# Local attention with the probabilities divided before they are turned, and its output taken turned

## The chip, the cores and the metric

The program runs on one core of a Trainium2 chip. Its time is the device time of one execution in microseconds (us); for the kernel before, three runs gave 4851.37, 4846.79 and 4844.91 us, median 4846.79. The engines of the core work at the same time, each through its own list of instructions in order: TensorE (PE in the profile, its weight loads PEld), VectorE (DVE), ScalarE (ACT), GpSimd (POOL) and SyncE (SP, which here starts transfers).

## What is computed

The program is two transformer-like blocks. The change lies in the first one's local attention and in the place where its result is used:

```python
def latent_window_attention(q, k, v, kc, vc, sink):        # blocks of 128 queries, 8 query heads, 2 key/value heads
    s_loc = einsum('bnqgrd,bnkgd->bngrqk', qb, kb) * scale  # own block and both neighbours, |i - j| <= 128
    s_ctx = einsum('bnqgrd,bcgd->bngrqc', qb, kc) * scale   # 256 context keys
    s_loc = where(valid, s_loc, -inf)
    p = softmax(concatenate([s_loc, s_ctx, s_sink], axis=-1), axis=-1)
    return einsum(p_loc, vb) + einsum(p_ctx, vc)            # ya, 1024 x 512

def merge_branches(ya, yr, gate_logits, w_branch_attn, w_branch_rwkv, w_out):
    return (ga * (ya @ w_branch_attn) + gr * (yr @ w_branch_rwkv)) @ w_out
```

## The kernel before

The program is a row of stages with a barrier behind each. The stage of the change is `window_attention`. It has 32 steps u, one for each of the 8 blocks n of 128 queries and each m of 0 to 3; a step does two query heads, m (with key/value head 0, "head 0" below) and m + 4 (with key/value head 1, "head 1"). A head has 512 key columns in the first and last block (2 local tiles of 128 and 2 of context) and 640 in the other six (24 of the 32 steps). The order on each engine is written out by hand.

The parts of a step:

- `scores(u)` on PE: queries times keys into the PSUM tile pS, which has two buffers, u % 2. It waits until both copies of step u - 2 have read the buffer (`copied_a`, `copied_v`).
- `maxima(u)` on DVE: adds the window mask in PSUM (L1245, or L1248 where there are two local tiles), reduces to the row maximum (L1252), and forms the bias nm (L1254) and the sink's exponent shift (L1255).
- `exps(u)` on ACT: two exponentials from PSUM to the SBUF tile prob, each with its row sum (L1206), then that of the sink (L1208, which signals `rested`).
- `turn(u)` on PE: eight or ten transposes of prob through the identity back into the same buffer of pS (L1158).
- `copy(u)`: the turned probabilities go from pS to probT in SBUF, tiles 0 to 5 on ACT (L1216, L1220), the last four on DVE (L1261).
- `weigh(u)` on PE: probT as weights, the values v as the 64 columns that move (L1173), into the PSUM tile pO; queries are then on the partitions.
- `outputs(u)` on DVE: sum plus sink, its reciprocal (L1268, L1269), and pO times that into out (L1271).
- once per block, `turn_out` on PE (four transposes of out, L1180) and `copy_out` on DVE (L1279) into yT, in which the later stages read the result.

The orders of the loops are, for each u: PE turn(u), weigh(u - 1), scores(u + 2), and turn_out behind each fourth; ACT exps(u), copy(u); DVE copy(u), outputs(u - 1), copy_out behind each fourth, maxima(u + 2). Ahead of the loop stand scores(0), scores(1), maxima(0) and maxima(1). POOL only splits a block of weights for the next stage (`ahead.split`, a cast and a subtraction of 128x1024) at the start, and SP loads the mask, the sink and those weights.

`merge_branches` is a stage far behind; it multiplies the attention's result, which has been in DRAM meanwhile, with column blocks m of `w_branch_attn`. SP loads block m of both branch matrices while block m - 2 is done; the first block is loaded ahead by `BranchAhead`, one stage earlier.

## Time and profile before

| | |
|---|---|
| median of three runs | 4846.79 us |
| profiled execution, its span (the page gives no other time for it) | 4847.7 us |
| PE busy | 4373.6 us, 90% |
| PE weight loads busy | 3433.8 us, 71% |
| DVE busy | 2090.7 us, 43% |
| ACT busy | 1367.4 us, 28% |
| POOL busy | 1059.3 us, 22% |

Busy is the time in which at least one instruction of the engine ran. The window attention stage runs from about 365 us to 538 us of the span; its lines are a small part of the list of groups on the page, so it has to be read from the timeline of that stretch. "PEclk" in the view of windows is the clock that TensorE was granted: 1.00 is 2.4 GHz, 0.50 is 1.2 GHz.

### The profile page before, as it was taken

The numbers are of one execution on the slowest core, as the hardware profiler recorded it, in microseconds if no ns is written. First come the engines' busy times: TensorE is split into PE (matmuls) and PEld (weight loads), VectorE is DVE, ScalarE is ACT, GpSimd is POOL, SyncE is SP. The second block draws the span as 40 slices with busy tenths as digits, with TensorE's granted clock in tenths as the row PEclk, the third lists the DMA queues.
The fourth block names the chain that finished last, engine by engine and source line by source line (L and its number), as shares of the span: only waits on it lengthen the run. The fifth ranks groups of instructions, "written<-read, shape, count | busy, mean of one in ns | idle before, by whom it ended". The sixth has DMA issues, their size and how long they took to land. (4 is left out here: it accounts for less than half of the span.)

```text
span 4847.7 us, 89240 instructions
## 1 busy us (share of the span) xinstructions
PE 4373.6 (90%) x39266; PEld 3433.8 (71%) x39266; DVE 2090.7 (43%) x3010; ACT 1367.4 (28%) x2034; POOL 1059.3 (22%) x756
## 2 busy tenths in 40 slices
PE   6998996999998989999989889997999788996997
PEld 3878885999894468888867657764776574774775
DVE  2027545444444233323422244426665414434886
ACT  2114213222221110000012133324665212322774
POOL 2310123444432123333322010021221211010211
PEclk9999997999999999999999899998999888998998
DMA  7310100000007311111131000037997210002998
GB/s 279 100 49 7 49 23 27 4 4 4 4 4 293 109 35 49 51 48 48 48 108 32 29 20 1 18 126 276 304 301 235 84 33 23 1 27 109 345 375 287
DMA packets 322593, 480.30 MB, mean 99 GB/s; under 512 B 43665, under 2 KB 201322, under 8 KB 313042
## 3 DMA queue, kind: packets, MB, share of 16 engines
q1 hardware_dynamic: 301778, 399.61, 24.0%
q0 software_dynamic: 17024, 63.11, 4.6%
q10 hardware_dynamic: 3456, 12.58, 0.7%
q8 instruction: 276, 4.52, 0.4%
q14 instruction: 59, 0.48, 0.0%
HBM read 420.71 MB, written 54.53 MB: 98 GB/s over the span
## 5 line engine op out<-in xcount | busy, mean ns | idle before, releaser
L3919 DVE TENSOR_TENSOR l_experts_lo<-l_raw_room,l_experts_hi 128x1024 fp32r<-128x1024 f32 x256 | 300.0, 1219 | 59.0 <-ACT l_experts_hi L3852 58.5
L3852 ACT ACTIVATE l_experts_hi<-l_raw_room 128x1024 fp32r<-128x1024 f32 x256 | 256.0, 1058 | 63.8 <-PEq L3458 28.6
L185 PE MATMUL mlp_ps<-h_hi,mlp_w_hi 128*128 128x512 f32 x512 | 200.8, 392 | 9.1 <-DVE h_lo L595 9.1
L185 PE MATMUL mlp_ps<-h_lo,mlp_w_hi 128*128 128x512 f32 x512 | 199.9, 391 | 0.0
L185 PE MATMUL mlp_ps<-h_hi,mlp_w_lo 128*128 128x512 f32 x512 | 199.9, 390 | 0.0
L1812 POOL TENSOR_TENSOR rec_lv<-rec_ab,rec_masks 128x512 f32<-128x512 f32 x120 | 145.2, 1227 | 246.2 <-DVE rec_ab L1729 159.4
L1748 DVE TENSOR_TENSOR rec_x<-rec_x,rec_all_ps 128x1024 f32<-128x1024 f32 (+1 forms) x100 | 111.4, 1114 | 196.8 <-PE rec_all_ps L1530 196.8
L2393 ACT ACTIVATE mlp_hid_hi<-mlp_pos 128x1024 f32 x32 | 34.0, 1062 | 569.3 <-DVE mlp_pos L2403 569.3
L160 POOL CAST mlp_w_hi<-mlp_w 128x1024 fp32r<-128x1024 f32 x64 | 66.8, 1043 | 497.2 <-issue 228.0
L185 PE MATMUL mlp_ps<-mlp_hid_hi,mlp_w_hi 128*128 128x512 f32 x448 | 174.3, 389 | 0.0
L185 PE MATMUL mlp_ps<-mlp_hid_lo,mlp_w_hi 128*128 128x512 f32 x448 | 174.3, 389 | 0.0
L185 PE MATMUL mlp_ps<-mlp_hid_hi,mlp_w_lo 128*128 128x512 f32 x448 | 174.3, 389 | 0.0
L2159 DVE SCALAR_TENSOR_TENSOR xT<-mlp_ps,mod,xT 128x1024 f32 x32 | 41.1, 1283 | 288.6 <-PE mlp_ps L185 268.7
L3919 DVE TENSOR_TENSOR l_experts_lo<-l_experts_raw_down,l_experts_hi 128x1024 fp32r<-128x1024 f32 x128 | 150.9, 1220 | 22.7 <-ACT l_experts_hi L3852 20.9
L3293 DVE TENSOR_REDUCE l_att_lead<-l_att_pS 128x1 f32<-128x1024 f32 x64 | 78.0, 1219 | 181.1 <-PE l_att_pS L3228 181.1
L3276 ACT ACTIVATE l_att_prob<-l_att_pS,l_att_nmax 128x1280 f32<-128x1280 f32 x64 | 84.9, 1327 | 251.8 <-DVE l_att_nmax L3297 251.8
L162 POOL TENSOR_TENSOR mlp_w_lo<-mlp_w,mlp_w_hi 128x1024 fp32r<-128x1024 f32 x64 | 153.7, 2402 | 5.1
L3249 PEld LDWEIGHTS l_att_pO<-l_v,l_att_probT 128*128 128x128 f32 x1280 | 145.3, 192 | 12.2 <-issue 9.9
L3249 PE MATMUL l_att_pO<-l_v,l_att_probT 128*128 128x128 f32 x1280 | 151.4, 278 | 1.8 <-DVE l_mixT L3312 1.8
L3223 PE MATMUL l_att_pS<-l_kn,l_qn 128*128 128x512 f32 (+1 forms) x384 | 147.9, 536 | 4.7 <-PEq L2946 4.7
L3717 POOL DMA_INDIRECT l_experts_xs<-s_h,l_idx x48 | 53.3, 1111 | 430.2 <-PE l_experts_pX L3759 213.8
L1530 PE MATMUL rec_all_ps<-rec_x,rec_lv 64*64 64x64 f32 x3200 | 113.5, 220 | 34.5 <-issue 34.5
(717 smaller groups left out, 11457.8 us busy)
## 6 DMA issues: line engine op xcount, KB each, us to landing
l_raw_room<-in_w_gate_dram SPq DMA_DIRECT2D x128, 512.0 KB, 6.7
l_raw_room<-in_w_up_dram SPq DMA_DIRECT2D x128, 512.0 KB, 8.0
l_experts_raw_down<-in_w_down_dram SPq DMA_DIRECT2D x64, 1024.0 KB, 8.8
rec_out_w_ada<-in_w_ada_dram SPq DMA_DIRECT2D x24, 1024.0 KB, 12.1
mlp_w<-in_w_mlp_up_dram SPq DMA_DIRECT2D x32, 512.0 KB, 3.9
mlp_w<-in_w_mlp_down_dram SPq DMA_DIRECT2D x32, 512.0 KB, 3.8
l_choose_w_ada<-in_w_ada_dram POOLq DMA_DIRECT2D x16, 1024.0 KB, 16.5
l_in_w<-in_w_in_dram SPq DMA_DIRECT2D x18, 512.0 KB, 3.9
```

The costliest lines, as they stand in the source:

```text
L160: nc.gpsimd.tensor_copy(self.hi[b], self.raw[b]).then_inc(self.hi_done[b], 1)
L162: nc.gpsimd.tensor_tensor(self.lo[b], self.raw[b], self.hi[b].bitcast(F32), ALU.subtract).then_inc(self.split_done[b], 1)
L185: mm = self.nc.tensor.matmul(ps[0:rows, c, 0:n], w[b][:, k, 0:rows], x[:, k, t0:t0 + n], start=(k + j == 0), stop=(k == kt - 1 and j == 2))
L1530: mm = nc.tensor.matmul(banks[d][r, bank, j * RCH:(j + 1) * RCH], left(j)[r], right(j)[r], start=(n == 0), stop=(n == len(terms) - 1))
L1748: nc.vector.tensor_tensor(own, own, banks[d][:, 1 + q:3], ALU.subtract).then_inc(dve_done[d], 1)
L1812: nc.gpsimd.tensor_tensor(b["lv"][:, lv % 2], b["ab"][:, :, 0], masks[:, d, lv].unsqueeze(1).to_broadcast([P, 8, RCH]), ALU.mult).then_inc ...
L3223: nc.tensor.matmul(pS[:, j, c:c + w], q_nope[:, 2 * hp + j, t], k_nope[:, 2 * hp + j, k0 + c:k0 + c + w], start=True, stop=False)
L3249: mm = nc.tensor.matmul(pO[:, j, 0:VD], probT[:, j, k], v[:, k0 // P + k, (h + j) * VD:(h + j + 1) * VD], start=(k == 0), stop=(k == nt - 1))
L3276: nc.scalar.activation(prob[:, j], pS[:, j, 0:NK], ACT.Exp, bias=nmax[:, j:j + 1], scale=SC, accum_out=total[:, j:j + 1]).then_inc(sums[j], 1)
L3293: nc.vector.tensor_reduce(lead[:, j:j + 1], pS[:, j, 0:LEAD], AX.X, ALU.max, negate=True)
L3852: nc.scalar.activation(hi[:, q % RING], piece(e, u), ACT.Copy).then_inc(hi_done, 1)
L3919: nc.vector.tensor_tensor(lo[:, q % RING], piece(e, u), hi[:, q % RING].bitcast(F32), ALU.subtract).then_inc(lo_done, 1)
```

## The change

The probabilities are divided by their sum in SBUF, by GpSimd, before they are turned. `outputs` is parted: the sum and its reciprocal become `invert(u)` on DVE, and POOL's `divide(u)` multiplies the two heads of prob by it, in place, one instruction for each head. PE's transposes wait for `divided` and no longer for the exponentials' sums. `weigh` exchanges its operands: the values (128 rows, 64 columns for each head) are the weights, and probT moves, 128 columns at a time; head 0 takes columns 0 to 63 of the array and head 1 columns 64 to 127, in turns. pO then holds the output turned, so `out`, `turn_out` and `copy_out` go, and `outputs(u)` is a plain copy of 128x128 into yT. In yT, tile m now holds heads m and m + 4 instead of two neighbours, so the rows of `w_branch_attn` are loaded in that order, in two transfers of 64 partitions instead of one of 128 (`load_branch`).

The exponentials now run one step ahead: ACT's order is exps(u + 1), copy(u); exps(u) waits for the end of turn(u - 2), as prob has two buffers. DVE's is invert(u + 1), copy(u), outputs(u - 1), maxima(u + 2). POOL does the split behind the first four divisions.

```diff
--- before.py
+++ after.py
@@ -1104,15 +1104,14 @@
         prob, probT = s.sb("prob", [P, 2, 2, 5 * P]), s.sb("probT", [P, 2, 10, P])
         nmax, nm, shift, inv = (s.sb(x, [P, 2, 2]) for x in ("nmax", "nm", "shift", "inv"))
         rest, total = (s.sb(x, [P, 4, 2]) for x in ("rest", "total"))
-        out = s.sb("out", [P, 2, H * HD])
         pS, pO = s.ps("pS", [P, 2, 3 * 512]), s.ps("pO", [P, 2, 512])
-        pY = pO[:, :, P:3 * P].rearrange("p b (t i) -> p b t i", i=P)
         loaded, ready, s_full, max_done, sums = (s.sem("loaded"), s.sem("ready"), s.sem("s_full"), s.sem("max"),
                                                  s.slots("sums"))
         t_done, rested, copied_a, copied_v, pv_done = (s.slots("t_done"), s.sem("rested"), s.sem("copied_a"),
                                                        s.sem("copied_v"), s.sem("pv"))
         side_done = s.sem("side")
-        o_done, turned_out, y_copied, chain_sem = s.sem("o"), s.sem("turned_out"), s.sem("y_copied"), s.sem("chain")
+        divided = s.slots("divided")
+        o_done, inv_done, chain_sem = s.sem("o"), s.sem("inv_done"), s.sem("chain")
         with nc.Block() as block:
             @block.sync
             def _(sp):
@@ -1122,7 +1121,18 @@

             @block.gpsimd
             def _(pool):
+                def divide(u):
+                    n, m = STEPS[u]
+                    pool.wait_ge(inv_done, u + 1)
+                    for j in heads:
+                        own = prob[:, u % 2, j, 0:P * len(keys(n, j))]
+                        nc.gpsimd.tensor_scalar(own, own, inv[:, u % 2, j:j + 1], None, ALU.mult).then_inc(divided[j], 1)
+
+                for u in range(4):
+                    divide(u)
                 ahead.split(pool)
+                for u in range(4, len(STEPS)):
+                    divide(u)

             @block.tensor
             def _(pe):
@@ -1149,11 +1159,9 @@

                 def turn(u):
                     n, m = STEPS[u]
-                    pe.wait_ge(sums[0], u + 1)
                     for j in heads:
+                        pe.wait_ge(divided[j], u + 1)
                         for k in range(len(keys(n, j))):
-                            if (j, k) in ((0, 4), (1, 0)):
-                                pe.wait_ge(sums[1], u + 1)
                             c = base(n, j) + k * P
                             tr = nc.tensor.transpose(pS[:, u % 2, c:c + P], prob[:, u % 2, j, k * P:(k + 1) * P], ident)
                             if (j, k) == (0, 3):
@@ -1164,21 +1172,17 @@
                     n, m = STEPS[u]
                     pe.wait_ge(copied_a, u + 1)
                     pe.wait_ge(copied_v, u + 1)
-                    if n:
-                        pe.wait_ge(y_copied, n)
-                    for j in heads:
-                        tiles = keys(n, j)
-                        first = 0 if j == 0 else 10 - len(tiles)
-                        for k, t in enumerate(tiles):
-                            mm = nc.tensor.matmul(pO[:, u % 2, j * HD:(j + 1) * HD], probT[:, u % 2, first + k],
-                                                  v[:, t, j * HD:(j + 1) * HD], start=(k == 0), stop=(k == len(tiles) - 1))
+                    if u >= 2:
+                        pe.wait_ge(o_done, u - 1)
+                    tiles = [keys(n, j) for j in heads]
+                    count = len(tiles[0])
+                    for k in range(count):
+                        for j in heads:
+                            mm = nc.tensor.matmul(pO[j * HD:(j + 1) * HD, u % 2, 0:P],
+                                                  v[:, tiles[j][k], j * HD:(j + 1) * HD],
+                                                  probT[:, u % 2, k if j == 0 else 10 - count + k], start=(k == 0),
+                                                  stop=(k == count - 1), tile_position=(0, j * HD))
                     mm.then_inc(pv_done, 1)
-
-                def turn_out(n):
-                    pe.wait_ge(o_done, 4 * n + 4)
-                    for t in range(4):
-                        tr = nc.tensor.transpose(pY[:, t // 2, t % 2], out[:, n % 2, t * P:(t + 1) * P], ident)
-                    tr.then_inc(turned_out, 1)

                 scores(0)
                 scores(1)
@@ -1188,10 +1192,7 @@
                         weigh(u - 1)
                     if u + 2 < len(STEPS):
                         scores(u + 2)
-                    if u and u % 4 == 0:
-                        turn_out(u // 4 - 1)
                 weigh(len(STEPS) - 1)
-                turn_out(NB - 1)

             @block.scalar
             def _(act):
@@ -1201,6 +1202,8 @@
                     n, m = STEPS[u]
                     p = u % 2
                     act.wait_ge(max_done, u + 1)
+                    if u >= 2:
+                        act.wait_ge(t_done[1], u - 1)
                     for j in heads:
                         N, c = P * len(keys(n, j)), base(n, j)
                         nc.scalar.activation(prob[:, p, j, 0:N], pS[:, p, c:c + N], ACT.Exp, bias=nm[:, p, j:j + 1],
@@ -1221,8 +1224,10 @@
                             "p (k t) -> p k t", t=P)[:, 0:4:3], ACT.Copy)
                     ins.then_inc(copied_a, 1)

+                exps(0)
                 for u in range(len(STEPS)):
-                    exps(u)
+                    if u + 1 < len(STEPS):
+                        exps(u + 1)
                     copy(u)

             @block.vector
@@ -1261,36 +1266,31 @@
                     nc.vector.tensor_copy(probT[:, u % 2, 6:10], pS[:, u % 2, 1024:1536].rearrange(
                         "p (k t) -> p k t", t=P)).then_inc(copied_v, 1)

+                def invert(u):
+                    p = u % 2
+                    dve.wait_ge(rested, u + 1)
+                    if u >= 2:
+                        dve.wait_ge(divided[1], u - 1)
+                    chain(nc.vector.tensor_tensor(inv[:, p], total[:, u % 4], rest[:, u % 4], ALU.add))
+                    nc.vector.reciprocal(inv[:, p], inv[:, p]).then_inc(inv_done, 1)
+
                 def outputs(u):
                     n, m = STEPS[u]
-                    p = u % 2
-                    dve.wait_ge(rested, u + 1)
-                    chain(nc.vector.tensor_tensor(inv[:, p], total[:, u % 4], rest[:, u % 4], ALU.add))
-                    chain(nc.vector.reciprocal(inv[:, p], inv[:, p]))
                     dve.wait_ge(pv_done, u + 1)
-                    nc.vector.tensor_tensor(
-                        out[:, n % 2].rearrange("p (j m i) -> p j m i", j=2, i=HD)[:, :, m],
-                        pO[:, p, 0:2 * HD].rearrange("p (j i) -> p j i", i=HD),
-                        inv[:, p].unsqueeze(2).to_broadcast([P, 2, HD]), ALU.mult).then_inc(o_done, 1)
-
-                def copy_out(n):
-                    dve.wait_ge(turned_out, n + 1)
-                    for b in range(2):
-                        ins = nc.vector.tensor_copy(yT[:, 2 * b:2 * b + 2, n * P:(n + 1) * P], pY[:, b])
-                    ins.then_inc(y_copied, 1)
+                    nc.vector.tensor_copy(yT[:, m, n * P:(n + 1) * P], pO[:, u % 2, 0:P]).then_inc(o_done, 1)

                 maxima(0)
                 maxima(1)
+                invert(0)
                 for u in range(len(STEPS)):
+                    if u + 1 < len(STEPS):
+                        invert(u + 1)
                     copy(u)
                     if u:
                         outputs(u - 1)
-                    if u and u % 4 == 0:
-                        copy_out(u // 4 - 1)
                     if u + 2 < len(STEPS):
                         maxima(u + 2)
                 outputs(len(STEPS) - 1)
-                copy_out(NB - 1)

@@ -2162,6 +2162,14 @@
     return read_out


+def load_branch(eng, w, mats, m, loaded):
+
+    by_heads = mats[0].rearrange("(j m i) c -> j i m c", j=2, i=HD)
+    for j in range(2):
+        eng.dma_start(w[64 * j:64 * j + 64, 0], by_heads[j][:, :, m * P:(m + 1) * P]).then_inc(loaded, 16)
+    eng.dma_start(w[:, 1], by_tiles(mats[1])[:, :, m * P:(m + 1) * P]).then_inc(loaded, 16)
+
+
 class BranchAhead:


@@ -2174,8 +2182,7 @@

     def load(self, sp):
         sp.dma_start(self.room[:], by_tiles(self.dram)).then_inc(self.loaded, 16)
-        for j in range(2):
-            sp.dma_start(self.w[:, j], by_tiles(self.mats[j])[:, :, 0:P]).then_inc(self.loaded, 16)
+        load_branch(sp, self.w, self.mats, 0, self.loaded)


 def merge_branches(nc, name, ident, ya, yr, mats, gates_dram, out, x, xT, ahead, source):
@@ -2212,9 +2219,7 @@
                 def weights(m):
                     if m >= 2:
                         sp.wait_ge(ps_full, at["out", m - 2] + 1)
-                    for j in range(2):
-                        sp.dma_start(w[:, m % 2, j], by_tiles(mats[j])[:, :, m * P:(m + 1) * P]
-                                     ).then_inc(w_full[m % 2], 16)
+                    load_branch(sp, w[:, m % 2], mats, m, w_full[m % 2])

                 def gates(m):
...
```

What is left out are the counts of the loads of `w_branch_attn` in `merge_branches` (48 for 32, 64 for 48).

The row of DVE in the steps with three local tiles, before, from the masks of one step to those of the next; the names are the tiles and semaphores of the stage:

```order
115 L1245 TENSOR_TENSOR window_pS<-window_pS,window_window 128x2x128 [waits window_s_full]
116 L1245 TENSOR_TENSOR window_pS<-window_pS,window_window 128x2x128
117 L1252 TENSOR_REDUCE window_nmax<-window_pS 128x1 [waits window_chain]
118 L1252 TENSOR_REDUCE window_nmax<-window_pS 128x1
119 L1254 SCALAR_TENSOR_TENSOR window_nm<-window_nmax,window_nsk 128x2 [waits window_chain]
120 L1255 TENSOR_TENSOR window_shift<-window_nm,window_sk 128x2 [waits window_chain]
121 L1261 COPY window_probT<-window_pS 128x512 [waits window_pv,window_t_done1]
122 L1268 TENSOR_TENSOR window_inv<-window_total,window_rest 128x2 [waits window_rested]
123 L1269 RECIPROCAL window_inv<-window_inv 128x2 [waits window_chain]
124 L1271 TENSOR_TENSOR window_out<-window_pO,window_inv 128x2x64 [waits window_pv,window_chain]
125 L1245 TENSOR_TENSOR window_pS<-window_pS,window_window 128x2x128 [waits window_s_full]
```

The same place of DVE in the changed kernel:

```order
119 L1250 TENSOR_TENSOR window_pS<-window_pS,window_window 128x2x128 [waits window_s_full]
120 L1250 TENSOR_TENSOR window_pS<-window_pS,window_window 128x2x128
121 L1257 TENSOR_REDUCE window_nmax<-window_pS 128x1 [waits window_chain]
122 L1257 TENSOR_REDUCE window_nmax<-window_pS 128x1
123 L1259 SCALAR_TENSOR_TENSOR window_nm<-window_nmax,window_nsk 128x2 [waits window_chain]
124 L1260 TENSOR_TENSOR window_shift<-window_nm,window_sk 128x2 [waits window_chain]
125 L1274 TENSOR_TENSOR window_inv<-window_total,window_rest 128x2 [waits window_divided1,window_rested]
126 L1275 RECIPROCAL window_inv<-window_inv 128x2 [waits window_chain]
127 L1266 COPY window_probT<-window_pS 128x512 [waits window_pv,window_t_done1]
128 L1280 COPY y<-window_pO 128x128 [waits window_pv]
129 L1250 TENSOR_TENSOR window_pS<-window_pS,window_window 128x2x128 [waits window_s_full]
```

The two instructions on inv, which stood behind the copy into probT and belonged to the step before, now stand ahead of it, directly behind the shift, and belong to the step whose maxima have just been taken.

ACT's row in the changed kernel at the same steps, where the pair of exponentials of one step stands ahead of the copies of the step before:

```order
69 L1209 ACTIVATE window_prob,window_total<-window_pS,window_nm 128x640 [waits window_t_done1,window_max]
70 L1209 ACTIVATE window_prob,window_total<-window_pS,window_nm 128x640
71 L1211 ACTIVATE window_rest<-window_shift 128x2
72 L1219 ACTIVATE window_probT<-window_pS 128x512 [waits window_pv,window_t_done0]
73 L1209 ACTIVATE window_prob,window_total<-window_pS,window_nm 128x640 [waits window_t_done1,window_max]
```

The order of the kinds of work is as it was (exponentials, then copies), but each copy is now that of a step one earlier than the exponentials in front of it.

## Rows read from the trace of the kernel before

**Rows 1.** Timeline of one step: start us, us, engine, line, operation, tiles [idle before].

```profile
448.63 1.36 PE L1144 MATMUL window_pS<-rkv 64*128 64x128 f32 x12
450.03 0.76 DVE L1245 TENSOR_TENSOR window_pS<-window_pS,window_window 128x256 f32<-128x256 f32 x2 [0.95 <-PE window_pS L1144]
...
452.61 0.16 DVE L1255 TENSOR_TENSOR window_shift<-window_nm,window_sk 128x2 f32<-128x2 f32 x1
452.69 0.69 DVE L1261 COPY window_probT<-window_pS 128x512 f32<-128x512 f32 x1
...
453.29 0.15 DVE L1268 TENSOR_TENSOR window_inv<-window_total,window_rest 128x2 f32<-128x2 f32 x1
453.48 0.17 DVE L1269 RECIPROCAL window_inv<-window_inv 128x2 f32<-128x2 f32 x1
...
453.52 1.36 PE L1144 MATMUL window_pS<-rkv 64*128 64x128 f32 x12
...
454.36 0.20 ACT L1208 ACTIVATE window_rest<-window_shift 128x2 f32<-128x2 f32 x1
...
454.81 1.31 PE L1158 MATMUL window_pS<-ident,window_prob 128*128 128x128 f32 x10
...
455.51 0.60 ACT L1216 ACTIVATE window_probT<-window_pS 128x512 f32<-128x512 f32 x1 [0.95 <-PE window_pS L1158]
...
456.16 0.38 ACT L1220 ACTIVATE window_probT<-window_pS 128x256 f32<-128x256 f32 x1
```

**Rows 2.** Timeline of PE, scores(2) and scores(31).

```profile
376.49 2.08 PE L1144 MATMUL window_pS<-rkv 64*128 64x256 f32 x8 [0.87 <-DVE window_probT L1261]
...
526.73 1.14 PE L1144 MATMUL window_pS<-rkv 64*128 64x256 f32 x8 [0.76 <-DVE window_probT L1261]
```

**Rows 3.** Timeline of step 3, which has two local tiles.

```profile
383.14 0.50 DVE L1248 TENSOR_TENSOR window_pS<-window_pS,window_window 128x128 f32<-128x128 f32 x2 [0.71 <-PE window_pS L1144]
...
385.19 0.16 DVE L1255 TENSOR_TENSOR window_shift<-window_nm,window_sk 128x2 f32<-128x2 f32 x1
...
386.73 0.20 ACT L1208 ACTIVATE window_rest<-window_shift 128x2 f32<-128x2 f32 x1
```

**Rows 4.** Groups of instructions by line, PE: busy us, mean ns.

```profile
L1173 PE MATMUL window_pO<-rkv,window_probT 128*128 128x64 f32 x608 | 71.8, 273 | 0.1
...
L2012 PE MATMUL rec_out_pa<-ident,rec_out_rs 128*64 128x128 f32 x64 | 4.1, 276 | 1.6 <-DVE rec_out_yn L2084 1.6
```

**Rows 5.** Groups of instructions by line, POOL: busy us, mean ns.

```profile
L753 POOL TENSOR_TENSOR out_rows<-out_rows,out_gate_row 128x1024 f32<-128x1024 f32 x4 | 11.4, 2848 | 14.3 <-ACTq L756 12.5 <-DMA out_rows<-s_acc 1.7
L1802 POOL COPY rec_v<-rkv 128x512 f32<-128x512 f32 x20 | 11.7, 615 | 0.0
```

**Rows 6.** Timeline of the stage's start, POOL's split beside DVE and ACT.

```profile
370.39 1.04 POOL L125 CAST rkv_first_hi<-rkv_first_w 128x1024 fp32r<-128x1024 f32 x1 [39.02 <-DMA rkv_first_w<-in_w_in_dram]
370.40 1.04 DVE L1255 TENSOR_TENSOR window_shift<-window_nm,window_sk 128x2 f32<-128x2 f32 x1
371.36 0.48 DVE L1248 TENSOR_TENSOR window_pS<-window_pS,window_window 128x128 f32<-128x128 f32 x2
371.51 2.34 POOL L127 TENSOR_TENSOR rkv_first_lo<-rkv_first_w,rkv_first_hi 128x1024 fp32r<-128x1024 f32 x1
...
373.64 1.97 PE L1158 MATMUL window_pS<-ident,window_prob 128*128 128x128 f32 x8 [6.67 <-ACT window_prob L1206]
...
374.15 0.20 ACT L1208 ACTIVATE window_rest<-window_shift 128x2 f32<-128x2 f32 x1
```

**Rows 7.** Timeline of the stage's last instruction.

```profile
536.97 0.76 DVE L1279 COPY y<-window_pO 128x256 f32<-128x256 f32 x2 [0.75 <-PE window_pO L1180]
```

**Rows 8.** Windows: stretch, busy us (count) of PE, PEld, DVE, ACT, POOL; PEclk; DMA.

```profile
445.00:465.00 20.00, 18.82 (x167) 17.86 (x167) 15.74 (x42) 10.35 (x26) 0.00 (x0) 1.00 0.00 1
3300.00:3310.00 10.00, 7.17 (x40) 2.99 (x40) 9.55 (x22) 2.05 (x2) 0.53 (x1) 0.66 1.02 425
```

**Rows 9.** DMA issues by line: KB each, median us to landing.

```profile
merge_w<-in_w_branch_attn_dram SPq DMA_DIRECT2D x7, 256.0 KB, 2.7
```

More of the change, by code:

```diff
@@ L2254, in _ @@
                         if i:
-                            pe.wait_ge(w_full[i % 2], 32 * ((i + 1) // 2))
+                            pe.wait_ge(w_full[i % 2], 48 * ((i + 1) // 2))
                         else:
-                            pe.wait_ge(ya.loaded, 48)
+                            pe.wait_ge(ya.loaded, 64)
                         for j in range(2):
@@ L2272, in load @@
                         act.dma_start(rows[:, i % 2 * 2 + r], x[t * P:(t + 1) * P, :]).then_inc(row_loaded[i % 2], 16)
-                act.wait_ge(w_full[1], 32)
+                act.wait_ge(w_full[1], 48)
                 load(0)
```

## The prediction

> **What bounds the stage now.** The page puts PE at 90% of the span, but an average over all stages says nothing of one that fills 173 us of it, so I went to the timeline of the stage. One step of 640 key columns shows what ends last [rows 1]: scores(u + 2) starts at 448.63; the masks at 450.03, 1.40 later, and DVE had been idle for 0.95 us before them, until those scores were there; the shift ends at 452.77, 2.74 later; DVE's copy, which belongs to the step before, starts 0.08 ahead of that end and takes 0.69; and scores of the next step start at 453.52, 0.14 behind it. 1.40 + 2.74 - 0.08 + 0.69 + 0.14 = 4.89 us, the whole period. So the loop is closed through DVE's order: maxima(u + 2) stands ahead of copy(u + 1), and scores(u + 3) waits for that copy. The exponentials (to 454.56) and the transposes (from 454.81) are not in this loop; they run beside it. PE is nearly full too, 18.82 of 20 us at clock 1.00 [rows 8]. All 29 intervals from scores(2) to scores(31) together take 526.73 - 376.49 = 150.2 us [rows 2].
>
> **What the new order does to this loop.** In the changed kernel DVE has invert(u + 1) between maxima(u + 1) and copy(u). It waits for `rested` of step u + 1, which ACT signals only when the exponentials of that same step have ended, and these need the maxima that DVE has just finished. So DVE stands still for the whole of the exponentials in every step. Behind it in DVE's queue is the copy into probT for which the next scores on PE wait, and behind those the next masks. What ran beside the loop is put into it. Step by step, from the start of scores to the start of the next:
> - scores to masks, unchanged: 1.40;
> - masks to the end of the shift, unchanged: 2.74;
> - end of the shift to the end of the sink's exponential: 454.56 - 452.77 = 1.79 [rows 1];
> - DVE picks up the signal (0.04, an estimate from the distance between other engines' ends and starts there), sum and reciprocal take 453.65 - 453.29 = 0.36, the copy starts 0.08 ahead of their end and takes 0.69, scores start 0.14 later: 1.15.
>
> That is 7.08 us for 4.89. ACT's own two copies also stand behind the exponentials; from 455.51 to 456.54 they take 1.03 [rows 1], started some 0.09 early as ACT's instructions do there, which ends within 0.1 of DVE's copy, so it makes no difference which is last. With two local tiles: scores are 1.14 instead of 1.36 long [rows 1, 2], so 1.18 to the masks; masks to shift 385.35 - 383.14 = 2.21; to the end of the exponentials 386.93 - 385.35 = 1.58 [rows 3]; and 1.15: 6.12 us.
>
> Of the 29 intervals, 24 are those of steps with three local tiles (4 to 27) and 5 with two (2, 3, 28 to 30): 24 x 7.08 + 5 x 6.12 = 169.9 + 30.6 = 200.5 us against 150.2: **+50.3 us**. The turns and copies of the output, which went once a block, are inside the 150.2, so what they save is already counted.
>
> **The division on POOL.** No row shows this instruction. POOL's copy of 512 columns takes 615 ns, 1.20 ns a column; its dearest elementwise row is 2848 ns for 1024, 2.78 a column [rows 5]. For 640 columns that is 0.77 to 1.78 us, for two heads 1.5 to 3.6. I take about 0.9 each, near the copy, since one large input is read. The division of step u + 1 starts when its reciprocal ends, 0.75 before scores(u + 2), so it ends 0.8 to 2.9 behind the start of these. PE is in order: after the scores (1.36) come the transposes (1.31 [rows 1]), and they must be done when ACT has ended the next exponentials, 1.40 + 2.74 + 1.79 = 5.93 behind the start of scores. With the dear end they are done at 4.2. So the division costs nothing in the steady state up to (5.93 + 0.75 - 0.1 - 1.31) / 2 = 2.6 us each; it is paid once at the start and once at the end. The cover is DVE's own wait and maxima: without them it would cost its full length.
>
> **PE's work** falls, and nothing waits for it. `weigh` has 608 instructions in 71.8 us, 118 ns each. The same form as the new one (128 rows, 64 columns of array, 128 moving, both halves in turns) stands elsewhere in the program with 64 in 4.1 us, 64 ns each [rows 4]; so 20 of them fall from 2.4 to 1.3 us. PE then does 1.36 + 1.31 + 1.3 = 4.0 us in a period of 7.08. I count zero for this, since weigh(u - 1) has some 3 us of room even at its old length. TensorEngine Tiling of the Trainium skill (section Key Properties) says that a change of tiling mode drains TensorE, and the new kernel has three modes in a step for two before. No run here shows the price of one; it would fall on turns of work that have the room just named, so by that rule as without it the sum stays.
>
> **Start and end.** At the start the split has moved behind the divisions. Before, the shift took 1.04 us beside POOL's cast, where it takes 0.16 elsewhere, so 0.88 comes back: exps(0) ended at 374.35 [rows 6] and will end near 373.5. Then 0.4 for the reciprocal, 1.2 to 2.8 for two divisions of 512 columns, half of 1.97 for the last four transposes at the low clock, 0.9 for DVE's copy and the way to it: scores(2) at 377.0 to 378.6 instead of 376.49, middle **+1.2**. At the end, before, 537.73 - 526.73 = 11.0 us [rows 2, 7]; now 1.18 + 2.21 + 1.58 + 0.4 to the reciprocal, 1.2 to 2.8 for the divisions, 0.5 for four transposes, 0.8 for the copy, 1.0 to 1.9 for sixteen of `weigh`, 0.4 for the last copy: 9.3 to 11.8, middle **-0.7**.
>
> **The loads of w_branch_attn** become two of half the height; `merge_w` lands in 2.7 us [rows 9], asked for two blocks of matrix work ahead, and the first block a stage ahead. Zero.
>
> **The clock.** PE's share falls from 94% [rows 8] to about 4.0 / 7.08 = 57%, with a gap of 2.5 to 3.3 us in each step. In a later stage where PE is busy 7.17 of 10 us, with short gaps, the granted clock is 0.66 [rows 8], so part of it at 1.2 GHz. On the path only the scores feel it: 2.08 instead of 1.14 us [rows 2], 0.9 a step. None of the steps would be 0, all of them 29 x 0.9 = 26 us. I take a third, since a slow PE fills its own gaps and the clock returns: **+9**. [...]
>
> **Sum** against the profiled execution: 4847.7 + 50.3 + 1.2 - 0.7 + 9 = 4907.5. Its span is 0.9 us above the median of the runs (4846.79), so the forecast is 4907 us, 60 slower.
>
> **Rivals.**
> 1. GpSimd holds DVE (slower still). The shift's 1.04 us ended when the cast did [rows 6]: DVE waited for POOL. If copy(u), which starts just as the division of u + 1 does, were held in the same way, each step would gain the length of one division or more, 0.8 to 1.8 us, over 31 steps 24 to 55: 4931 to 4962. Against it: the masks at 371.36 ran in 0.48 beside POOL's subtraction, 0.50 without [rows 3, 6], and they read PSUM as the copy does; only the instruction with two inputs from SBUF was held. The GPSIMD Engine Reference of the Trainium skill (Specifications) names these two kinds, two SBUF inputs and the two-port modes, as the ones that contend; the trace agrees for the first. DVE's instructions with two such inputs (nm, shift, the sum) fall in times when POOL is done.
> 2. PE bounds, and the kernel gets faster. If the invert did not hold DVE (the exponentials ended beside other DVE work), the step would be DVE's sum, 2.74 + 0.36 + 0.69 + 0.3 with scores half hidden, about 4.7, PE's being 4.0, and the turn_outs gone: 29 x (5.18 - 4.7) = 14 us less, 4833. It decides when `rested` of a step is there before its own maxima end, which cannot be, as the order on DVE stands. The full PE of today speaks for it, nothing else.
> 3. The clock stays full and all fits: 4898. This is the lower half of my own case.
> 4. The division is above 2.6 us each and POOL enters the loop: 2 us a step for each us over. It needs 4.1 ns a column, half as much again as the dearest row.
>
> **Chances.** My forecast with rival 3 in it: 85%, 4893 to 4930. Rival 1: 7%. Rival 4: 4%. Rival 2: 3%. The last 1% is that gains I do not see bring it back to no change. The range for eight in ten is 4882 to 4934: its lower end leaves 16 us for waits that overlap better than I lay them end to end, its upper end takes in nearly the whole half-clock case. 0.2% (9.7 us) is about what a measurement of this kernel can tell from no change: faster 3%, same 1%, slower 96%.
>
> **What would show it.** In the profile after: the sum on inv waits 1.5 us or more for ACT's sink exponential in every step, some 45 to 55 us in all; the starts of scores lie 7.1 us apart; the masks wait for scores as before; `weigh` takes about 65 ns an instruction; PE waits for DVE's or ACT's copy for about 3 us a step; the division takes 0.8 to 1.8 us and no transpose waits for it but the first and the last. I am wrong in the mechanism if DVE does not wait for `rested`, or if scores start less than 6 us apart; wrong in size if the clock column shows 0.5 throughout or if copies of 0.69 grow.

## The result

The changed kernel takes 4909.64 us (median of 4 runs, 4906.55 to 4916.46), the kernel before 4845.85 (4 runs beside them). The ratio is 1.0134 with an interval of 1.0121 to 1.0148, so the change makes the kernel 64 us slower. The forecast was 4907 us, with a range of 4882 to 4934. The profiled executions spanned 4907.9 and 4847.7 us.

### The profile page after: what moved, and what is told of

Same layout as the page of the kernel before. It is cut to its first block and busy times, and to the rows that moved or that the text cites. A ratio compares the mean times of both kernels' runs of the same rounds, so it can differ in the third digit from the quotient of the medians.

```text
span 4907.9 us, 89270 instructions
## 1 busy us (share of the span) xinstructions
PE 4370.6 (89%) x39234; PEld 3412.0 (70%) x39234; DVE 2088.5 (43%) x2994; ACT 1361.3 (28%) x2034; POOL 1170.7 (24%) x820
## 5 line engine op out<-in xcount | busy, mean ns | idle before, releaser
L1129 POOL TENSOR_SCALAR window_prob<-window_prob,window_inv 128x640 f32<-128x640 f32 (+1 forms) x64 | 114.7, 1804 | 149.4 <-DVE window_inv L1275 149.4
```

The lines of the kernel that those rows point to most:

```text
L1129: nc.gpsimd.tensor_scalar(own, own, inv[:, u % 2, j:j + 1], None, ALU.mult).then_inc(divided[j], 1)
```

## The profile after

One step of 640 key columns in the timeline of the changed kernel (start us, us, engine, line, operation, tiles [idle before <- releaser]), to be laid beside [rows 1]:

```profile
440.91 1.36 PE L1154 MATMUL window_pS<-rkv 64*128 64x128 f32 x12 [1.93 <-DVE window_probT L1266]
442.20 0.76 PE L1166 MATMUL window_pS<-ident,window_prob 128*128 128x128 f32 x5
442.31 0.76 DVE L1250 TENSOR_TENSOR window_pS<-window_pS,window_window 128x256 f32<-128x256 f32 x2 [1.35 <-PE window_pS L1154]
...
444.06 0.77 PE L1166 MATMUL window_pS<-ident,window_prob 128*128 128x128 f32 x5 [1.09 <-POOL window_prob L1129]
...
444.75 1.31 PE L1181 MATMUL window_pO<-window_probT,rkv 128*64 128x128 f32 x20
444.89 0.16 DVE L1260 TENSOR_TENSOR window_shift<-window_nm,window_sk 128x2 f32<-128x2 f32 x1
445.09 0.80 ACT L1209 ACTIVATE window_prob<-window_pS,window_nm 128x640 f32<-128x640 f32 x1 [4.56 <-DVE window_shift L1260]
...
446.65 0.20 ACT L1211 ACTIVATE window_rest<-window_shift 128x2 f32<-128x2 f32 x1
446.74 0.59 ACT L1219 ACTIVATE window_probT<-window_pS 128x512 f32<-128x512 f32 x1
446.88 0.16 DVE L1274 TENSOR_TENSOR window_inv<-window_total,window_rest 128x2 f32<-128x2 f32 x1 [1.82 <-ACT window_rest L1211]
447.07 0.17 DVE L1275 RECIPROCAL window_inv<-window_inv 128x2 f32<-128x2 f32 x1
447.16 0.69 DVE L1266 COPY window_probT<-window_pS 128x512 f32<-128x512 f32 x1
447.22 0.39 ACT L1223 ACTIVATE window_probT<-window_pS 128x256 f32<-128x256 f32 x1
447.34 1.88 POOL L1129 TENSOR_SCALAR window_prob<-window_prob,window_inv 128x640 f32<-128x640 f32 x1 [3.33 <-DVE window_inv L1275]
...
447.99 1.32 PE L1154 MATMUL window_pS<-rkv 64*128 64x128 f32 x11 [1.93 <-DVE window_probT L1266]
```

Scores start at 440.91 and again at 447.99: 7.08 us. Every link is there: 1.40 to the masks, 2.74 to the end of the shift, 1.80 to the end of the sink's exponential, 1.14 from there over sum, reciprocal and copy. DVE stands still for 1.82 us in front of the sum. The copy of probT, for which PE waits 1.93 us, is queued behind it. Before, that copy followed directly on the shift. Of the 3 us that I had PE wait in a step, 1.93 stand here and 1.09 in front of the second head's transposes.

The waits of 385 to 580 us (for whom: us in total, times, longest), and the groups of the stage:

```profile
ACT window_prob L1209 <- DVE window_shift L1260: 131.6, 27, 6.8
...
PE window_pS L1154 <- DVE window_probT L1266: 51.9, 26, 4.8
...
DVE window_inv L1274 <- ACT window_rest L1211: 48.5, 27, 1.8
```
```profile
L1129 POOL TENSOR_SCALAR window_prob<-window_prob,window_inv 128x640 f32<-128x640 f32 x48 | 89.9, 1884 | 84.4 <-DVE window_inv L1275 84.4
L1129 POOL TENSOR_SCALAR window_prob<-window_prob,window_inv 128x512 f32<-128x512 f32 x16 | 24.8, 1562 | 65.0 <-DVE window_inv L1275 65.0
```

DVE and ACT now wait for each other in turns: in the first window below DVE is busy 54% of the time, ACT 38%. The windows (stretch, busy us (count) of PE, PEld, DVE, ACT, POOL; PEclk; DMA), the last the whole stage; the next fence is the stage before the change:

```profile
425.00:455.00 30.00, 16.26 (x168) 13.19 (x168) 16.10 (x44) 11.43 (x33) 15.57 (x9) 1.00 0.01 1
455.00:465.00 10.00, 8.77 (x59) 7.09 (x59) 4.71 (x14) 2.52 (x7) 6.67 (x4) 0.66 0.00 0
465.00:475.00 10.00, 7.17 (x65) 6.15 (x67) 5.60 (x14) 2.70 (x8) 3.98 (x3) 0.83 0.00 0
595.00:605.00 10.00, 6.28 (x56) 5.11 (x54) 2.57 (x9) 2.62 (x7) 3.10 (x2) 0.75 0.00 0
366.48:605.32 238.84, 149.86 (x1264) 119.41 (x1265) 118.89 (x321) 77.98 (x217) 118.02 (x66) 0.85 0.01 4
```
```profile
364.98:538.37 173.39, 154.38 (x1297) 142.97 (x1297) 123.47 (x337) 83.91 (x217) 3.38 (x2) 0.96 0.02 5
```

The stage, from its first scores to the first matmul of the next, grew from 173.39 to 238.84 us, by 65.5. It comes apart as follows:

| part | before | after | grew | forecast |
|---|---|---|---|---|
| first scores to scores(2) | 11.51 | 14.15 | +2.6 | +1.2 |
| scores(2) to scores(31) | 150.24 | 210.24 | +60.0 | +59.3 (loop 50.3, clock 9) |
| scores(31) to the next stage | 11.64 | 14.45 | +2.8 | -0.7 |
| outside the stage | 4674.3 | 4669.1 | -5.2 | 0 |

## Experiments

Each ran beside runs of the kernel before on the same chip (medians 4847 to 4852); ratios are to those. "Stage" is the stretch of the table above, "loop" scores(2) to scores(31), 29 intervals. Stage, loop and clock come from one profiled execution of each kernel, ratios from all its runs. Code is shown in part ("..."), and the orders of a loop are written in one line.

**1. No division, the new order kept.** It leaves the division of the probabilities out, so its output is not divided.

```
-    nc.gpsimd.tensor_scalar(own, own, inv[:, u % 2, j:j + 1], None, ALU.mult).then_inc(divided[j], 1)
...
+    pe.wait_ge(sums[0], u + 1)      # transposes wait for the exponentials, of head 1: sums[1]
     for j in heads:
-        pe.wait_ge(divided[j], u + 1)
```

With no division in front of it, POOL's split stands at the start again, here and in experiments 3 and 9.

> The changed kernel with GpSimd's division left out (the result of the attention is then not divided by its sum) and the transposes waiting for the exponentials' sums; every order as changed. Theory (DVE stands in front of its copy for the exponentials, the division is beside the loop): starts of scores stay 7.08 us apart in the steps with three local tiles; only the start (2 us), the end (3 us) and the one step that the split of weights held (2 us) get shorter, so 4900 to 4906 us. Rival (the two divisions, 3.7 us a step, are what stretches the step): the step falls to about 5 us and the time to some 4850.

Measured: 4901.98 us, ratio 1.0104 [1.0084, 1.0124], loop 211.89, stage 234.70. POOL has nothing to do in the loop, and DVE waits 1.82 us as in the changed kernel:

```profile
440.68 0.16 DVE L1270 TENSOR_TENSOR window_inv<-window_total,window_rest 128x2 f32<-128x2 f32 x1 [1.82 <-ACT window_rest L1209]
...
441.79 2.17 PE L1150 MATMUL window_pS<-rkv 64*128 64x128 f32 x12 [3.23 <-DVE window_probT L1264]
```

The steady interval is 7.08 without any division. That the division stretches the step falls: it costs about 4 us of the stage (5.8 at the two ends, less 1.7 by which the loop was longer here, at a clock of 0.83 in the stage and without the split in it). The second row shows scores at half clock: 2.17 us instead of 1.36, and intervals of 8.2 where they occur.

**2. The order alone, in the kernel before.** The output is turned by `turn_out` as before, and nothing is divided on POOL; DVE's sum and reciprocal ahead of its copy, exponentials of u + 1 ahead of ACT's copy.

```
+    invert(u + 1)      # DVE: waits for rested(u + 1), ahead of copy(u)
     copy(u)
...
+    exps(u + 1)        # ACT: ahead of copy(u), was behind it
```

> The kernel before (values move, division behind the product on DVE, nothing on GpSimd), with only the changed order: ACT exps(u + 1) then copy(u), DVE sum and reciprocal of step u + 1 ahead of copy(u). Theory: the step goes from 4.89 to 7.08 us, and each fourth one has 1.25 more for the turned output as before: 150.2 becomes about 209 us, 4846 + 59 + 3 for the clock = 4908 us. Rival (the turned form is what costs): within 5 us of the kernel before.

Measured: 4930.76 us, ratio 1.0163 [1.0142, 1.0184], loop 230.21, stage 256.49. The order alone costs as much as the whole change, and by the medians and the stage's trace (238.84 in the changed kernel) more; the intervals of the two ratios touch.

```profile
442.07 0.16 DVE L1270 TENSOR_TENSOR window_inv<-window_total,window_rest 128x2 f32<-128x2 f32 x1 [1.82 <-ACT window_rest L1210]
...
443.31 1.36 PE L1144 MATMUL window_pS<-rkv 64*128 64x128 f32 x12 [2.42 <-DVE window_probT L1265]
...
445.29 0.76 DVE L1285 COPY y<-window_pO 128x256 f32<-128x256 f32 x2 [1.94 <-PE window_pO L1180]
445.97 0.75 DVE L1249 TENSOR_TENSOR window_pS<-window_pS,window_window 128x256 f32<-128x256 f32 x2
```

The plain steps take 7.20, since the copy here waits for the reciprocal's end. Each fourth step also has the copy of the turned output (445.29) ahead of the masks, which then start 2.66 behind the scores instead of 1.40. What the turned output removes (turn_out and copy_out, half of `weigh`) is therefore worth 20 us of loop in this order (230.21 against 210.24), of which the steps themselves explain some 12 (1.24 in each of seven fourth steps, 0.12 in every step); the rest is the clock's, as far as the traces tell. My expectation was 23 us too low. It had the 1.25 of each fourth step, and one at full clock did take 8.44 us for 7.20; what it priced too low was the clock, at 3 us: 0.82 over the stage, with scores of up to 2.51 us and steps of 8.3 to 10.0 where it was low.

**3. Both orders back, no division.** Again the output is not divided: what the turned form would be worth with a division that costs nothing.

```
-    exps(u + 1); copy(u)                                    # ACT
+    copy(u); exps(u + 1)
-    invert(u + 1); copy(u); outputs(u - 1); maxima(u + 2)   # DVE
+    copy(u); outputs(u - 1); invert(u + 1); maxima(u + 2)
```

> The changed kernel with GpSimd's division left out (result not divided by its sum) and both orders as they were: ACT copy(u), exps(u + 1); DVE copy(u), outputs(u - 1), sum and reciprocal of u + 1, maxima(u + 2). Theory: the loop is then maxima 2.74 + exponentials 1.79 + sum and reciprocal 0.4 = 5.0 us (4.2 with two local tiles), 141 us for the 29 intervals: 4838 us, a little faster than before. Rival (the order has no part): 4900.

Measured: 4835.35 us, ratio 0.9956 [0.9934, 0.9978], loop 139.38, every long step 4.90.

```profile
445.72 0.16 DVE L1270 TENSOR_TENSOR window_inv<-window_total,window_rest 128x2 f32<-128x2 f32 x1 [1.01 <-ACT window_rest L1209]
```

The period of [rows 1] is back. DVE still waits for the exponentials in every step, 1.01 us, but now behind its copy, so that PE no longer waits for them. The turned form itself gains: the plain steps are as long as before (4.89), and some 9 of the 11 us are the fourth steps, which took 6.15 in six blocks while the output was turned.

**4. DVE's order alone back.** The division stays on POOL; DVE copies, then inverts.

```
-    invert(u + 1); copy(u); outputs(u - 1); maxima(u + 2)
+    copy(u); outputs(u - 1); invert(u + 1); maxima(u + 2)
```

> The changed kernel with DVE's sum and reciprocal of u + 1 moved behind copy(u) and outputs(u - 1); ACT still does the exponentials of u + 1 ahead of its copies of u. Theory: ACT's own copies are the second closed way round, 0.24 us shorter than DVE's (they end at 447.61, DVE's at 447.85): 6.84 us a step, 31 x 0.24 = 7 us less, 4902 us. Rival (DVE's wait is the only cause): the step falls to 5 us, 4850.

Measured: 4892.42 us, ratio 1.0078 [1.0059, 1.0096], loop 192.99, stage 222.89.

```profile
445.03 0.16 DVE L1274 TENSOR_TENSOR window_inv<-window_total,window_rest 128x2 f32<-128x2 f32 x1 [0.17 <-ACT window_rest L1211]
...
445.37 0.39 ACT L1223 ACTIVATE window_probT<-window_pS 128x256 f32<-128x256 f32 x1
...
445.82 1.36 PE L1154 MATMUL window_pS<-rkv 64*128 64x128 f32 x12 [1.29 <-ACT window_probT L1223]
```

DVE's wait is gone (0.17 instead of 1.82), and the step is 6.77, no more than 0.31 shorter: PE now waits for ACT's copies, which stand behind the same exponentials. The change had closed the loop twice, on DVE and on ACT. The exponentials' order on ACT alone was not put back. I had expected 4902. Of the 17 us of loop that this order saved, some 7 are the shorter steps and 2 the split's hold (experiment 7), which falls beside the path here; the rest goes with the clock of the stage, 0.93 instead of 0.85, which I had not counted.

**5. Both orders back, the division on POOL kept.** The same orders as in 3, with the division.

> The changed kernel, division on GpSimd included, with both orders as they were (ACT copy(u), exps(u + 1); DVE's sum and reciprocal behind its copy). Theory: the division that the changed order hid now closes the loop: division 3.74 + way and transposes of the second head 0.9 + ACT's copy 0.44 + exponentials 1.79 + sum and reciprocal 0.4 = 7.25 us a step, so 4905 to 4920 us, no gain. Rival (the order was the only cost, GpSimd stays beside it): 5.0 us a step, about 4845.

Measured: 4916.79 us, ratio 1.0148 [1.0125, 1.017], loop 211.6 (29 intervals of 7.30 on average, the long ones mostly 6.5 and 8.0 to 8.8 in turns).

```profile
433.24 0.16 DVE L1274 TENSOR_TENSOR window_inv<-window_total,window_rest 128x2 f32<-128x2 f32 x1 [0.51 <-ACT window_rest L1211]
...
433.70 3.74 POOL L1129 TENSOR_SCALAR window_prob<-window_prob,window_inv 128x640 f32<-128x640 f32 x2 [3.37 <-DVE window_inv L1275]
...
436.13 0.23 DVE L1259 SCALAR_TENSOR_TENSOR window_nm<-window_nmax,window_nsk 128x2 f32<-128x2 f32 x1
...
437.50 1.33 PE L1166 MATMUL window_pS<-ident,window_prob 128*128 128x128 f32 x5 [0.73 <-POOL window_prob L1129]
...
438.86 0.69 DVE L1266 COPY window_probT<-window_pS 128x512 f32<-128x512 f32 x1 [2.30 <-PE window_pS L1166]
439.14 0.79 ACT L1209 ACTIVATE window_prob<-window_pS,window_nm 128x640 f32<-128x640 f32 x1
```

Now the 3.74 us of POOL stand in the loop: reciprocal, both divisions, transposes, copies, and only then the next exponentials. So the new order is what takes the division off the path, and it costs about as much as it hides. The row of DVE at 436.13 reads two tensors in SBUF while POOL divides, and takes 0.23 us: the division does not hold it (see the end of this document).

**6. PE's gap filled.** The changed kernel with every `weigh` done twice (same result); the gap in PE, not the path, is touched.

```
-    for k in range(count):
+    for k in [*range(count), *range(count)]:
```

> The changed kernel with the product with the values done twice a step (the second overwrites the first with the same): 1.31 us more for PE in each step, in its gap. Theory (some 8 us of the loss are the half clock that PE's gaps bring): the granted clock of the stage goes to 1.00 in nearly all steps and the time falls by 5 to 9 us, to about 4902. Rival (the clock does not depend on it, or PE becomes the bound): the same or slower, up to 4915.

Measured: 4911.77 us, ratio 1.0135 [1.0115, 1.0156], loop 204.5 against 210.24, stage 233.94 against 238.84, with 608 more matmuls.

```profile
385.00:395.00 10.00, 7.59 (x86) 6.07 (x84) 5.42 (x17) 4.05 (x12) 3.39 (x3) 0.92 0.00 0
425.00:455.00 30.00, 21.57 (x266) 18.26 (x262) 16.07 (x44) 11.45 (x33) 15.55 (x9) 1.00 0.01 1
455.00:465.00 10.00, 7.21 (x79) 6.09 (x79) 5.31 (x14) 2.52 (x7) 6.67 (x4) 1.00 0.01 2
465.00:475.00 10.00, 7.78 (x103) 6.85 (x105) 5.01 (x14) 4.10 (x12) 3.99 (x3) 1.00 0.01 2
```

At 455 to 475, where the changed kernel had 0.66 and 0.83, the clock is 1.00, and the slow intervals there are gone. So those intervals are the clock's, and the low clock went with PE's gaps. One trace of each kernel says this, and at 385 to 395 the clock was still 0.92. In experiment 4, where nothing was filled, it rose as well, with 1.29 us in front of the scores for 1.93. The gain of 5 us is in the trace of the stage alone; in the time of the whole it was not distinguishable from the changed kernel.

**7. The split ahead of all divisions.** One line on POOL moved back to where it was.

> The changed kernel with the split of the next stage's weights ahead of the first division again. Theory: the 2.09 us in which DVE's small instruction on nm is held by GpSimd's subtraction (interval of 9.01 us at scores 6) goes back to 7.08; at the start 0.9 us for the shift and 0.5 for nm come back, so 1 us less in all, which only the trace shows: 4908. Rival (that interval was long for another reason, the clock): it stays at 9.

Measured: 4904.55 us, ratio 1.012 [1.0097, 1.0142], loop 209.62, stage 238.26. In the changed kernel POOL and DVE at the split:

```profile
397.61 2.35 POOL L127 TENSOR_TENSOR rkv_first_lo<-rkv_first_w,rkv_first_hi 128x1024 fp32r<-128x1024 f32 x1
397.88 2.09 DVE L1259 SCALAR_TENSOR_TENSOR window_nm<-window_nmax,window_nsk 128x2 f32<-128x2 f32 x1
```

and in this one:

```profile
370.76 2.34 POOL L127 TENSOR_TENSOR rkv_first_lo<-rkv_first_w,rkv_first_hi 128x1024 fp32r<-128x1024 f32 x1
...
371.29 1.83 DVE L1257 SCALAR_TENSOR_TENSOR window_nm<-window_nmax,window_nsk 128x2 f32<-128x2 f32 x1
```

The hold moves with the split: an instruction of 0.16 us lasts until POOL's has ended. In the changed kernel it makes one interval 9.01 long; here the same interval is 8.23, for another reason (its scores ran at half clock, 2.51 us for 1.36), and the start is longer by 0.7 (14.88 for 14.15). The two stages are within 0.6 us of each other.

**8. All copies of probT on ACT, in the kernel before.** A test of the loop of [rows 1] by taking DVE's copy out of it.

```
-    dve.wait_ge(t_done[1], u + 1); nc.vector.tensor_copy(probT[:, u % 2, 6:10], ...)
+    act.wait_ge(t_done[1], u + 1); nc.scalar.activation(probT[:, p, 6:10], ..., ACT.Copy)
```

> The kernel before with all copies into probT on ACT (0.60 us more there for each step) and none on DVE. Theory of the loop before (scores, maxima, DVE's copy, scores = 4.89 us): it is broken, PE's own 4.7 to 4.8 us become the bound, 0.1 to 0.3 us a step less: 4836 to 4843 us, faster than both kernels. Rival (ACT's longer copies take DVE's place in the loop): the same or slower than before.

Measured: loop 138.88 against 150.24, plain steps of 4.71 to 4.90 for 4.89 and fourth steps of 5.23 for 6.15, stage 162.42 against 173.39. But the time is 4844.1 us, ratio 0.9993 [0.9981, 1.0004], no different from the kernel before, where I expected 4836 to 4843: the 11 us that the stage's trace shows do not come back in the whole, which here had 4680.6 us outside the stage. The loop was as I read it, with PE as the next limit; why the time outside the stage was longer I have not found.

**9. The division on ACT, both orders back.** The experiments name the price (POOL's 3.74 us) and the form that gains (3). So the division went to ACT, which was busy for 10.35 of 20 us in the kernel before [rows 8].

```
+    def divide(u):                       # ACT, behind exps(u)
+        act.wait_ge(inv_done, u + 1)
+        nc.scalar.activation(own, own, ACT.Copy, scale=inv[:, u % 2, j:j + 1])   # both heads
```

> The turned form with the order of the kernel before on DVE and ACT, and the division done on ACT behind the exponentials of its step (one activation with a scale for each partition, in place), so that neither GpSimd nor a DVE wait in the loop is needed. All of the result is computed. ACT then has in one closed loop: two exponentials and the sink's 1.79 us, the way over DVE's sum and reciprocal 0.40, two divisions of 640 columns at the length of an exponential of the same size (about 0.78 each) 1.55, the second head's transposes 0.65, its own second copy 0.45: 4.85 us, beside DVE's loop of 4.9. Theory (the cost sits in which waits stand in the loop, not in the division): about 4.9 to 5.1 us a step, 140 to 146 us from scores(2) to scores(31), 4838 to 4846 us, no slower than the kernel before. Rival (any division inside the loop costs its whole length, as it seemed in the kernel with both orders back and GpSimd dividing): a step of 4.9 + 1.55 + 0.4 = 6.9 us and about 4895 to 4900 us.

Measured: 4832.96 us (5 runs, 4821.86 to 4835.83), ratio 0.9965 [0.9951, 0.9979], loop 142.17, stage 167.22, all of the result computed. It beats both kernels.

```profile
441.23 0.16 DVE L1272 TENSOR_TENSOR window_inv<-window_total,window_rest 128x2 f32<-128x2 f32 x1 [0.68 <-ACT window_rest L1200]
...
441.62 1.55 ACT L1221 ACTIVATE window_prob<-window_prob,window_inv 128x640 f32<-128x640 f32 x2 [0.43 <-DVE window_inv L1273]
...
442.50 1.49 PE L1155 MATMUL window_pS<-ident,window_prob 128*128 128x128 f32 x10 [0.98 <-ACT window_prob L1221]
...
444.35 0.79 ACT L1198 ACTIVATE window_prob<-window_pS,window_nm 128x640 f32<-128x640 f32 x1
...
445.16 1.36 PE L1143 MATMUL window_pS<-rkv 64*128 64x128 f32 x12
```

The step is 4.96 on average (4.92 and 5.00 in turns), within the 4.9 to 5.1 that I had laid out (the time is 5 us below the 4838 to 4846 expected), and the rival (the division costs its length wherever it stands in the loop) falls: ACT's own loop had room for 1.55 us. Experiment 5 has the same orders and differs from this one only in the engine that divides and in where the split stands, so the loop's 211.6 us for 142.17 come from GpSimd's 3.74 us for ACT's 1.55, with what the clock adds (0.81 in the stage there, 0.95 here). Of the 13.7 us between the medians the stage shows 6.2; the rest lies outside it, where the profiled kernels lie anywhere between 4663.9 and 4681.9 us.

## Why the prediction was right

- **The loop**: right link by link. 7.08 us were forecast and measured, for the reason given; experiment 1 shows it without the division, experiment 2 without the rest of the change. 55.2 us of waiting in front of the sum over the stage, against 45 to 55.
- **The division's length**: wrong. 1884 ns for 640 columns lies outside my bounds of 0.77 to 1.78 and is twice the 0.9 that I took. I chose the copy's row as the nearest; POOL's dear row, 2.78 a column [rows 5], was the near one (2.94). It cost little because the reserve I had worked out was 2.6 each. Rival 4 did not happen.
- **"No transpose waits for it but the first and the last"**: wrong by that same size. The second head's transposes wait 1.09 us in every step. They have ended by 444.8, before the exponentials by 446.8, so the path does not see it.
- **Rival 1, GpSimd holds DVE**: the copy beside the division took 0.69 (447.16), as without it. But the two-input `nm` was held once, by the split that the change had moved into the loop: +1.9 us, a term I did not have. I had written that such instructions "fall in times when POOL is done", which in the loop holds for divisions, not for the split. Nor would divisions have held them: in experiment 5 they run beside them and take 0.16 to 0.48.
- **The clock**: 9 forecast. Of the loop's 9.74 us above 200.5, 1.93 are that hold, which leaves 7.8. The mixture was as I took it from [rows 8]: 1.00 over 30 us, then 0.66. That a third of the steps would be slow was a choice of mine, and that it came out so near is partly luck. Experiment 6 points to PE's gaps.
- **Start and end**: +2.6 and +2.8 instead of +1.2 and -0.7, 4.9 us together. At both ends the division has no cover and stands there twice at 1.55 us for 512 columns, and the last four transposes ran at half clock (1.11 us for the 0.66 of the four before them; 0.75 over 595 to 605). The middle of my own bounds for the end, 9.3 to 11.8 against 11.0, is -0.5 and not -0.7.
- **The whole**: the stage grew by 5.7 us more than forecast, and 5.2 less were spent outside it, for which no run gives a reason. That the total came within 3 us is luck to that extent; what is shown is the loop.
- **`weigh`**: 20 in 1.31 us, 65 ns each, as forecast, and nothing was waiting for it. In experiment 3 too the plain steps are as long as before; what the turned form gains there are the turns and copies of the output.

## What to carry to other kernels

Before moving a wait, ask what is queued behind it on its engine and whether a closed loop runs through that queue: nothing was late for the sum itself, but the copy behind it gave the whole wait to every step. When the price of hiding a slow instruction is a wait in the loop, compare it with doing that work on an engine with room, even inside the loop: POOL's 3.74 us could not be hidden for free, ACT's 1.55 could be carried.

## What was not expected of the hardware

- GpSimd's multiplication by a value for each partition, f32 in SBUF in place: 1884 ns for 640 columns, 1562 for 512, some 2.9 ns a column. The same on ScalarE took 821 and 714 ns.

```profile
L1221 ACT ACTIVATE window_prob<-window_prob,window_inv 128x640 f32<-128x640 f32 x48 | 37.2, 821 | 10.3 <-DVE window_inv L1273 10.3
...
L1221 ACT ACTIVATE window_prob<-window_prob,window_inv 128x512 f32<-128x512 f32 x16 | 10.7, 714 | 4.1 <-DVE window_inv L1273 4.1
```

- Whether GpSimd holds DVE depends on both instructions. DVE's of two columns with two SBUF inputs, 0.16 us long, were held to the end of GpSimd's cast (1.04 us, [rows 6]) and of its subtraction of two tensors (2.09 and 1.83 us, experiment 7). Beside its division, a tensor times one value for each partition, the same instructions took 0.16 to 0.48 us, mostly 0.16 to 0.24, some 40 of them in experiment 5. A copy from PSUM was not held by the division either (0.69 us).
- More work on TensorE made the loop shorter in the trace (204.5 for 210.24, experiment 6), with the granted clock of the stage at 0.95 for 0.85; the time of the whole did not show it.
